# Relative bias and causal mask of differential attention, accumulated in PSUM by TensorE

### Which function is being tuned?

```python
for i in range(s // BLOCK_Q):                  # blocks of 128 query rows
    q0, end = i * BLOCK_Q, (i + 1) * BLOCK_Q
    logits = jnp.einsum('bhmqd,bhmkd->bhmqk', q[:, :, :, q0:end], k[:, :, :, :end])
    dist = (q0 + jnp.arange(BLOCK_Q))[:, None] - jnp.arange(end)[None, :]
    bias = bias_dist[:, jnp.maximum(dist, 0)]
    logits = jnp.where(dist >= 0, logits + bias[None, :, None], -jnp.inf)
    probs = jax.nn.softmax(logits, axis=-1)
    attn = probs[:, :, 0] - lam * probs[:, :, 1]
    outs.append(jnp.einsum('bhqk,bhkd->bhqd', attn, v[:, :, :end]))
```

### Which lines change?

The bias and mask are no longer added by VectorE. TensorE accumulates them onto the logits in PSUM, as matmuls of the identity and 128-column pieces of `t5`, for both maps, behind the score matmuls of the item, and only then releases VectorE; the wait for `t5` moves to TensorE with them. In the planner the scores step costs 1.0 us more and the step of the maxima 0.4 us less.

```diff
@@ -388,8 +388,8 @@
                         back = 2 if i < 4 and it - 2 >= NSB else 1
                         used = [("l3", NSB - 2), ("l3", NSB - 1)] if it - back < NSB else [("p", it - back, 0), ("p", it - back, 1)]
                         if m == 0:
-                            add("pe", ("s", it), n / 500 + 0.2, *used)
-                        add("dve", ("x", it, m), vec(n) + 0.5, ("s", it))
+                            add("pe", ("s", it), n / 500 + 1.2, *used)
+                        add("dve", ("x", it, m), vec(n) + 0.1, ("s", it))
                         add("act", ("p", it, m), sca(n) + 0.1, ("x", it, m), freed)
                     add("dve", ("c1", it), 0.4, ("p", it, 0), ("p", it, 1))
                     add("act", ("cs", it), sca(n) + 0.1, ("c1", it))
@@ -1151,12 +1151,8 @@
 
                 _, i, hh = items[it]
                 n, p = (i + 1) * P, it % 2
-                near = min(n, 2 * P)
                 z = da_logits(it, m)
-                if it == NSB and m == 0:
-                    v.wait_ge(t5_in, 64)
                 v.wait_ge(S["da_z"], 2 * (it - NSB) + m + 1)
-                link(TT(z[:, n - near:n], z[:, n - near:n], t5[:, hh, 2 * P - near:2 * P], ALU.add))
                 V.tensor_reduce(stat[:, 16 + 4 * p + m:17 + 4 * p + m], z, AX.X, ALU.max, negate=True).then_inc(S["da_max"], 1)
 
             def combine(it, step):
@@ -1579,6 +1575,7 @@
             def da_scores(it):
                 _, i, hh = items[it]
                 h, j, n = hh % 2, hh // 2, (i + 1) * P
+                near = min(n, 2 * P)
                 back = 2 if i < 4 and it - 2 >= NSB else 1
                 if it - back < NSB:
                     pe.wait_ge(S["sb_log"], NSB)
@@ -1588,9 +1585,13 @@
                     e = min(n, c + 512)
                     for m in range(2):
                         lo = HD * h + 32 * m
-                        last = MM(da_logits(it, m)[:, c:e], qk[lo:lo + 32, 4 + j, i * P:(i + 1) * P], qk[lo:lo + 32, 6 + j, c:e], start=True, stop=True)
-                        if e == n:
-                            last.then_inc(S["da_z"], 1)
+                        MM(da_logits(it, m)[:, c:e], qk[lo:lo + 32, 4 + j, i * P:(i + 1) * P], qk[lo:lo + 32, 6 + j, c:e], start=True, stop=e <= n - near)
+                if it == NSB:
+                    pe.wait_ge(t5_in, 64)
+                for m in range(2):
+                    for c in range(n - near, n, P):
+                        last = MM(da_logits(it, m)[:, c:c + P], C(IDENT), t5[:, hh, c - n + 2 * P:c - n + 3 * P], start=False, stop=(c + P) % 512 == 0 or c + P == n)
+                    last.then_inc(S["da_z"], 1)
 
             def turn_weights(it, part):
                 kind, i, hh = items[it]
```

### Where does the old version spend its time?

How to read it: one execution, slowest core, us unless ns; L and a number is a source line. 1 busy time by engine, 2 the same in 40 slices (tenths; PEclk the granted TensorE clock), 3 DMA queues, 4 the chain that set the end, 5 groups by cost and what they waited for, 6 DMA issues and landing times.

```text
span 1219.9 us, 18618 instructions
## 1 busy us (share of the span) xinstructions
PE 1080.0 (89%) x7764; PEld 605.1 (50%) x7764; DVE 580.5 (48%) x951; ACT 386.4 (32%) x747; POOL 93.4 (8%) x83
## 2 busy tenths in 40 slices
PE   7999999999999989888899999999468999999700
PEld 4444444444444877766775555456344444443200
DVE  2130575470000776677599777742523233232248
ACT  0000120120001564674557565633002222221034
POOL 0011000100000101010000000110010000000040
PEclk9999979999999989998999999999559999999855
DMA  7281101000110000000003500035526999999474
GB/s 247 86 319 35 52 17 35 17 1 18 34 35 1 3 3 3 2 2 2 3 3 129 217 35 18 18 114 208 230 103 237 367 346 373 344 350 347 202 252 181
DMA packets 54439, 152.21 MB, mean 125 GB/s; under 512 B 8108, under 2 KB 32973, under 8 KB 47693
## 3 DMA queue, kind: packets, MB, share of 16 engines
q1 hardware_dynamic: 49164, 132.05, 29.7%
q0 software_dynamic: 5184, 18.88, 4.2%
HBM read 123.91 MB, written 27.00 MB: 124 GB/s over the span
## 4 chain that ended last, share of the span: by engine, by line
PE 75%; DVE 17%; DMA 4%; ACT 2%; issue 2%; SPq 1%; POOL 0%; POOLq 0%; DVEq 0%; ACTq 0%
PE pb L1442 24%; PE pb L1711 11%; PE pb L1652 9%; PE pb L1518 8%; PE pb L1437 5%; PE pb L1412 4%; PE pz L1591 2%; DVE mixT L1354 2%; PE pb L1620 2%; PE pz L1412 2%; DVE arena L1146 2%; PE pz L1671 2%; DVE arena L1386 1%; DMA mid<-in_moe_w_in 1%; PE pz L1575 1%
## 5 line engine op out<-in xcount | busy, mean ns | idle before, releaser
L1442 PE MATMUL pb<-arena 128*128 128x512 f32 x672 | 294.3, 599 | 2.1 <-DVE arena L992 2.1
L1442 PEld LDWEIGHTS pb<-arena 128*128 128x128 f32 x672 | 128.6, 192 | 164.5 <-issue 163.2
L1652 PE MATMUL pb<-mid,mixT 128*128 128x512 f32 x256 | 118.5, 597 | 0.5 <-DMA mid<-in_w_out 0.5
L1518 PE MATMUL pb<-arena 64*64 64x64 f32 x2944 | 109.5, 224 | 10.0 <-DVE arena L1104 4.9
L1518 PEld LDWEIGHTS pb<-arena 64*64 64x64 f32 x2944 | 97.6, 138 | 25.5 <-DVE arena L1104 7.5
L1352 DVE TENSOR_SCALAR mixT<-mixT 128x256 f32<-128x256 f32 x20 | 5.9, 294 | 184.9 <-ACT mixT L903 184.9
L737 ACT ACTIVATE mid<-pb 128x512 f32<-128x512 f32 x26 | 15.5, 598 | 186.5 <-PE pb L1442 186.5
L1711 PE MATMUL pb<-mid,mixT 128*128 128x512 f32 (+1 forms) x160 | 65.7, 624 | 7.6 <-DMA mid<-in_moe_w_in 7.6
L1652 PEld LDWEIGHTS pb<-mid,mixT 128*128 128x128 f32 x256 | 45.2, 190 | 44.9 <-issue 43.8
L1412 PE MATMUL pb<-cst,arena 128*128 128x128 f32 x352 | 62.0, 294 | 4.0 <-ACT arena L804 2.1
L804 ACT ACTIVATE arena<-pb 128x512 f32<-128x512 f32 (+3 forms) x96 | 46.4, 484 | 43.1 <-PE pb L1412 42.8
(11 more groups left out here) (250 smaller groups left out, 1553.8 us busy)
## 6 DMA issues: line engine op xcount, KB each, us to landing
mid<-in_moe_w_in SPq DMA_DIRECT2D x10, 2048.0 KB, 12.4
arena<-in_w_in SPq DMA_DIRECT2D x21, 512.0 KB, 3.9
vt<-in_moe_w_in SPq DMA_DIRECT2D x5, 2048.0 KB, 12.3
arena<-in_moe_w_in SPq DMA_DIRECT2D x5, 2048.0 KB, 13.2
mid<-in_moe_w_down SPq DMA_DIRECT2D x10, 1024.0 KB, 8.1
y_d<-mixT SPq DMA_DIRECT2D x20, 512.0 KB, 6.7
arena<-in_moe_w_down SPq DMA_DIRECT2D x9, 1024.0 KB, 6.2
qk<-in_moe_w_in SPq DMA_DIRECT2D x8, 1024.0 KB, 11.3
```

The source lines that it names most:

```text
L1442: last = MM(o, wring[:, t % 4, k, :], xT[:, k, half * 512:(half + 1) * 512], start=k == 0, stop=k == KD - 1)
L1518: mm = MM(o[hs, q, :], lhs, rhs, start=first, stop=final)
L1652: last = MM(bank[6 + c], mixT[:, k, i * P:(i + 1) * P], wout[k][:, c * 512:(c + 1) * 512], start=n == 0, stop=n == 7)
```

### What were the times without the change?

| | before |
|---|---|
| median of 3 runs | 1218.89 us |
| profiled execution: its own time, its span | 1221.84 us, 1219.9 us |
| TensorE matmul busy | 1080.0 us (89%) |
| VectorE busy | 580.5 us (48%) |
| ScalarE busy | 386.4 us (32%) |
| chain that ended last | PE 75%, DVE 17%, DMA 4% |
| mean granted TensorE clock | 0.935 of full speed |

### What happened to the run time?

New time over old: 1.0203, so slower.

| | before | after |
|---|---|---|
| median of 4 runs | 1219.50 us (1216.96 to 1220.94) | 1244.24 us (1242.59 to 1244.89) |
| ratio, 95% interval | | 1.0203 [1.0183, 1.0224] |
| profiled execution: its own time, its span | 1221.84, 1219.9 us | 1242.59, 1240.8 us |
| TensorE matmul busy, records | 1080.0 us, 7764 | 1103.0 us, 8004 |
| VectorE busy | 580.5 us | 555.6 us |

What follows compares the result with a forecast made beforehand. It took TensorE as the limit from about 667 us and, from 608 to 660 us, a chain through VectorE and TensorE by turns, counted zero. Sum: 1218.9 + 13.6 - 1.5 = 1231 us, 8 times in 10 between 1220 and 1244.

Steps and rivals of the forecast that it cites:

- The stretch up to 660 us: From 608 to 660 us: some 13 us leave VectorE, 12 us come to TensorE; counted zero, give or take 6 us.
- The stretch behind 667 us: Last 16 items among output projections: added TensorE records all on the path, 13.6 us; VectorE's removed additions hide.
- small waits on VectorE: Around 675 us: waits on VectorE that would go away, 1.5 us off the time.
- a record of 128 columns costs what one of 16 does: Identity matmuls: each record with a 128x128 weight load takes 0.106 us, for few columns or 128.
- The change of row groups ahead of it: At the mask matmuls: about 0.2 us of 0.64 us is a change the projection after the scores pays already.
- The reordered plan: Planner's fixed order of steps: the changed costs reorder it, give or take a few us.
- The way out that I named: Up to 660 us truly bound by VectorE: 13 us come off whole, reordering gives more, 1213 us; faster 0.11.

### Why was the prediction wrong: one stretch counted as zero?

The main cause of the 24.7 us is the time that TensorE needs for 120 added matmuls, each recorded as two instructions, so 240 records, in a region where TensorE had next to no slack, from the first differential score on and not only from the first projection on. With the engines in their old order the new instructions alone cost 27.0 us (1246.23 against 1219.23 us), with the matmuls for only the last 128 columns (64 of the 120) and the rest left to VectorE 15.8 us (1233.78 against 1217.99 us).

**The stretch up to 660 us.** I said that in this stretch, where RWKV rounds and the first 16 differential items run together, the time is held by VectorE and TensorE by turns, since VectorE was busy for 28.0 of 30 us and the chain of waits ran through both, and so I set 12 us more of TensorE off against 13 us less of VectorE: zero. This step failed. In the profiles the first projection came 12.0 us later, counted from the first score of stick-breaking attention (13.0 us with the engines in their old order). Here is the chain of waits of the kernel before in that stretch:

```profile
624.12 0.35 DVE pz L1159
624.50 0.42 DVE stat L1160
624.92 0.59 DVE arena L1109
625.52 0.33 DVE arena L1104
```

The chain (start us, us, what) goes through VectorE. The next fence is TensorE's own timeline of the kernel before (start us, us, line, what, records):

```profile
622.76 0.70 PE L1591 MATMUL pz<-qk 32*128 32x256 f32 x4
623.39 1.61 PE L1518 MATMUL pb<-arena 64*64 64x64 f32 x48
624.93 0.33 PE L1412 MATMUL pb<-cst,arena 128*128 128x128 f32 x1
625.19 0.70 PE L1591 MATMUL pz<-qk 32*128 32x256 f32 x4
625.82 1.61 PE L1518 MATMUL pb<-arena 64*64 64x64 f32 x48
```

It has no gap either: each group starts where the last one ended but for the overlap of the pipeline. Both engines were full at once. The busy time from 619 to 639 us, in the order TensorE, its weight loads, VectorE, ScalarE, GpSimd, was this before:

```profile
619.00:639.00 20.00, 19.92 (x404) 14.97 (x403) 19.45 (x59) 9.82 (x34) 0.00 (x0) 1.00 0.01 3
```

The same columns and stretch of the changed kernel:

```profile
619.00:639.00 20.00, 20.00 (x375) 16.20 (x376) 13.39 (x39) 8.60 (x28) 0.00 (x0) 1.00 0.01 2
```

TensorE was busy for 19.92 of 20 us, VectorE for 19.45, and over the whole stretch from 608 to 667.6 us TensorE for 57.88 of 59.6 us, so that relief of VectorE had 1.7 us of TensorE's idle time to win. Where two engines are full, taking work off one frees next to nothing, and adding to the other costs nearly all of it. With the additions taken away and nothing given to TensorE, the first projection came 1.1 us earlier and the last record of the router, which ends this region, 2.5 us (one profile each, so near the noise of a profile); with the identity matmuls in place, the additions on VectorE or off it made 0.4 us (1246.61 and 1246.23 us), which can't be told from zero. The row to look at was TensorE's 29.39 of 30 us from 630 to 660 us beside VectorE's 28.0; the chain names one engine at each moment even where two are equally late.

**The stretch behind 667 us.** I said 128 records at 0.106 us, 13.6 us for the last 16 items, all on the path, less 1.5 us for small waits on VectorE, so 12.1 us. Between the first projection and the last router record it was 14.9 us (15.7 us in the old order). The mechanism was right and the size 2.8 us too small. The 1.5 us did not come: with the matmuls in place, this stretch is 215.3 us long with the additions on VectorE and without them. That a record of 128 columns costs what one of 16 does I took from score records of 512 columns, 0.24 us each; those use 32 rows, and with 128 rows a record of 512 columns takes 0.43 us, so the ground was weak, though the price came out (four more records, 1.09 us for 0.64, are 0.11 us each). Eight records take 1.09 us in the chain, 0.24 over 8 x 0.106, and the projections behind them get 0.19 us back (1.72 for 1.91 us), as I had it. That is 0.90 us for an item, 14.4 us for 16.

**The change of row groups ahead of it.** I took the 0.2 us as already paid everywhere. Among the RWKV rounds it isn't: 48 of their records take 1.54 us directly behind the scores and directly behind the identity matmuls alike, so nothing is given back. In the kernel before, behind the scores:

```profile
608.24 0.42 PE pz L1591 x4
608.66 1.54 PE pb L1518 x48
```

And in the changed kernel, behind the identity matmuls:

```profile
615.37 0.64 PE pz L1593 x4
616.01 1.54 PE pb L1514 x48
```

So 4 items pay 0.64 us and 12 pay 1.09 us whole, 15.6 us and not 12. By this count both stretches together make 30.0 us; the kernels with and without the identity matmuls, both without VectorE's additions, stand 31.2 us apart at the last router record (one profile of each). The Trainium skill, TensorEngine Tiling (Array Packing), Key Properties, says that a change of tiling mode drains TensorE. The trace agrees as far as it goes: 0.19 to 0.24 us beside the records' own time when 128-row matmuls follow 32-row ones.

**The reordered plan.** I gave it a few microseconds either way. On the changed kernel it is not to be told from zero (1244.24 us in the new order, 1246.23 in the old, with overlapping intervals). On the kernel before, the same order costs 10.0 us (1229.19 against 1219.23 us): there TensorE waits 19.2 us up to the last router record in place of 5.2, and the likely reason is that the steps are planned around longer score work. In the changed kernel it waits 8.2 us, so this cost is not part of the 24.7 us.

**The way out that I named**, the early stretch bound by VectorE alone and 1213 us, had no ground: with the additions left out and nothing put in their place, the relief of VectorE was worth 2.5 us up to the last router record.

### What carries over to other kernels?

Before moving work from one engine to another, look in the same window at both: the busy time of each, and the receiving engine's list for gaps. The chain of waits runs through only one of two engines that are equally full, so its shares do not say what relief is worth; in this kernel only slack on the receiver would have made the move free. And when a plan made from costs is retuned along with a change, time the order and the instructions apart: here the order alone cost 10 us on the kernel before and nothing on the changed one.

### What did the runs show of the hardware?

- A recorded f32 matmul with a 128x128 weight load took 0.106 to 0.11 us back to back at the full granted clock, with 16 columns (1.69 us for 16 records) as with 128 (0.44 us for four transposes). The Trainium skill, TensorE: Matmul & The Clock Gate, LDWEIGHTS, has the number of weight columns over 1.2, in ns; an estimate from it is 107 ns for 128 columns. The trace agrees in the distance from one record to the next (0.106 us with 16 columns); the weight loads themselves are recorded as 186 to 192 ns long.
- Passing from 32-row to 128-row matmuls costs about 0.2 us, once, paid by whichever 128-row work comes first (identity matmuls 1.09 us for eight, projections 1.91 instead of 1.72 us for four). The 64-row RWKV rounds pay a fixed part too, whichever of the two they follow: in the changed kernel 8, 32 and 48 of their records take 0.38, 1.08 and 1.54 us behind identity matmuls, 0.029 us a record and 0.15 us once (an estimate from these times). So matmuls of another shape put between two groups pay for one change more.
- The part behind the router depends on the values that reach it: with bias and mask left out it was 15.8 us longer, with the same instructions on TensorE ahead of it.
